# State-space scan: the exponents of a unit as one product over 24 rows, four heads' exponentials as one instruction in PSUM

**Profile.** The page is one execution under the profiler, slowest core; times in us unless marked ns, Lnnn a source line. Parts: engine busy times, 40 slices in busy tenths (PEclk is TensorE's granted clock), DMA queues, the critical chain, the costliest instruction groups (busy, mean ns, idle before and its releaser), DMA issues.

```text
span 1615.7 us, 25691 instructions; the slowest of 8 cores (1605.3 to 1615.7 us)
## 1 busy us (share of the span) xinstructions
PE 1409.0 (87%) x8866; PEld 735.8 (46%) x8866; DVE 661.7 (41%) x1311; ACT 647.3 (40%) x1460; POOL 205.3 (13%) x202
## 2 busy tenths in 40 slices
PE   3689999999977888698888997798668999999997
PEld 3344444444434454444444445445443444444444
DVE  2411112111466564756665328715855221221124
ACT  2811111100666465536776146536737111111035
POOL 1110111110112120211111102004000000000000
PEclk9799999999988999899999999999988999999998
DMA  9939766695476861353333512010404333334503
GB/s 227 150 40 126 104 92 91 82 114 54 46 89 84 126 105 27 51 66 47 47 47 53 73 32 41 2 27 1 54 1 53 50 51 49 43 33 49 54 1 157
DMA packets 186706, 106.61 MB, mean 66 GB/s; under 512 B 77629, under 2 KB 183382, under 8 KB 186582
## 3 DMA queue, kind: packets, MB, share of 16 engines
q0 software_dynamic: 172320, 85.24, 42.3%
q1 hardware_dynamic: 14262, 19.73, 3.8%
HBM read 179.70 MB, written 10.49 MB: 118 GB/s over the span
## 4 chain that ended last, share of the span: by engine, by line
PE 70%; DVE 10%; ACT 7%; issue 7%; DMA 4%; SPq 1%; POOL 1%; DVEq 0%; ACTq 0%; POOLq 0%
PE PS L491 64%; DVE SB L1366 2%; DMA SB<-ffn_w_in 2%; ACT SB L1027 2%; DMA SB<-xin 2%; DVE SB L1377 2%; DVE SB L1405 1%; PE PS L507 1%; PE PS L761 1%; DMA y<-SB 1%; DVE SB L1159 1%; DVE SB L1281 1%; SPq L1640 1%; POOL SB L1567 1%; ACT SB L961 1%
## 5 line engine op out<-in xcount | busy, mean ns | idle before, releaser
L491 PE MATMUL PS<-SB 128*128 128x512 bf16 (+4 forms) x6140 | 1161.9, 348 | 60.1 <-DVE SB L1425 14.5
L491 PEld LDWEIGHTS PS<-SB 128*128 128x128 bf16 x6140 | 540.9, 100 | 654.1 <-issue 102.0
L1172 DVE TENSOR_TENSOR SB<-SB,PS 128x512 bf16<-128x512 f32 x132 | 90.5, 687 | 371.8 <-PE PS L491 363.4
L919 ACT ACTIVATE SB<-PS 128x512 f32<-128x512 f32 x132 | 78.5, 597 | 376.6 <-PE PS L491 376.5
L1165 DVE SCALAR_TENSOR_TENSOR SB<-PS,SB 128x512 f32<-128x512 f32 x96 | 71.7, 751 | 212.8 <-PE PS L491 212.8
L1027 ACT ACTIVATE SB<-PS,SB 128x128 f32<-128x128 f32 x384 | 108.4, 374 | 29.3 <-DVE SB L1405 25.5
L893 ACT ACTIVATE SB<-SB 128x512 bf16<-128x512 f32 x96 | 53.3, 618 | 160.9 <-DVE SB L1165 160.9
L1540 POOL DMA_DIRECT2D SB<-ffn_w_in x44 | 38.7, 885 | 466.5 <-PE PS L491 364.2
L1405 DVE TENSOR_TENSOR SB<-SB 128x512 bf16<-128x512 f32 x96 | 66.8, 706 | 20.8 <-ACT SB L1027 20.0
L1159 DVE TENSOR_TENSOR SB<-SB 128x512 f32<-128x512 f32 x96 | 60.8, 687 | 28.0 <-ACT SB L899 27.7
L1540 POOL DMA_DIRECT2D SB<-w_in x52 | 46.2, 898 | 188.2 <-PE PS L491 188.2
(11 more groups left out here) (149 smaller groups left out, 1148.4 us busy)
## 6 DMA issues: line engine op xcount, KB each, us to landing
SB<-ffn_w_in POOLq DMA_DIRECT2D x44, 512.0 KB, 8.2
SB<-w_mod POOLq DMA_DIRECT2D x18, 1024.0 KB, 13.5
SB<-ffn_w_out POOLq DMA_DIRECT2D x16, 704.0 KB, 8.4
SB<-w_in POOLq DMA_DIRECT2D x16, 512.0 KB, 8.0
SB<-w_in POOLq DMA_DIRECT2D x8, 1024.0 KB, 9.6
SB<-w_out POOLq DMA_DIRECT2D x8, 1024.0 KB, 9.7
SB<-xin SPq DMA_DIRECT2D x12, 512.0 KB, 20.2
SB<-w_in POOLq DMA_DIRECT2D x24, 256.0 KB, 6.5
```

Of the source, the lines that this page charges most:

```text
L491: ins = e.matmul(out, lhsT, rhs, start=(i == 0), stop=(i == last))
L919: e.activation(tmp[n % 3], banks.of("g", i, b, jj, t), AF.Silu).then_inc(*inc("sgt", i, b, jj, t))
L1172: e.tensor_tensor(actT[:, 2 * b + jj, t * 512:(t + 1) * 512], tmp[n % 3], banks.of("u", i, b, jj, t), ALU.mult).then_inc(*inc("actT", i, b ...
```

**Old kernel.**

| | us |
|---|---|
| time, median of 3 | 1726.57 |
| time, lowest and highest of the 3 | 1620.52, 1740.68 |
| the profiled execution's own time | 1617.26 |
| its span, slowest core (the 8 cores: 1605.3 to 1615.7) | 1615.7 |
| TensorE matmul busy (x8866) | 1409.0, 87% |
| VectorE busy (x1311) | 661.7, 41% |
| ScalarE busy (x1460) | 647.3, 40% |
| GpSimd busy (x202) | 205.3, 13% |

**Task.**

```python
def _ssd_scan(x, dt, a, bm, cm, h0):
    ...
    cum = jnp.cumsum(dt * a, axis=2)
    causal = jnp.tril(jnp.ones((CHUNK, CHUNK), bool))[None, None, :, :, None]
    seg = cum[:, :, :, None, :] - cum[:, :, None, :, :]
    decay_ts = jnp.exp(jnp.where(causal, seg, -jnp.inf))
    scores = jnp.einsum('bcthn,bcshn->bctsh', cm, bm) * decay_ts * dt[:, :, None, :, :]
    y_intra = jnp.einsum('bctsh,bcshp->bcthp', scores, x)
    ...
```

**Patch.** A unit's exponents become one product over 24 rows. Twelve rows carry the source's term of the four heads (minus the running sum plus log dt), twelve the target's running sum; each term is split into three bf16 parts, and selector rows of ones stand on the other side. To get them, VectorE writes the sums of a group to a zeroed f32 tile (three copies of each), TensorE transposes it (four transposes of 128x128 for four chunks), ScalarE copies the result to SBUF, and VectorE then splits the parts and writes the selectors and the masked targets (21 instructions for four chunks). In the loop, TensorE does the mask product and one product of 24 rows by 512 columns; ScalarE does one exponential of 128x512 without a bias, PSUM to the same PSUM; VectorE reads PSUM where it read SBUF. The bank of a unit is now released by the multiplication on VectorE and no longer by the exponential. A table of 12 columns is loaded for the selectors, and some tiles lie elsewhere (left out here).

```diff
@@ -128,6 +128,18 @@
                            (ident, d1F, triF, d1B, triB, d2F, d2B, ones, tri2, (triF - 1) * 30000.0, (triB - 1) * 30000.0)], axis=1)
 
 
+def host_rows():
+    r = np.arange(128) % 32
+    i, h = (r % 12) // 4, r % 4
+    src, tgt = (r < 12), (r >= 12) & (r < 24)
+    out = [-1.0 * (i >= 1), -1.0 * (i >= 2), src, tgt]
+    out += [tgt & (h == b) for b in range(4)] + [src & (h == b) for b in range(4)]
+    return np.stack([np.asarray(o, np.float32) for o in out], axis=1)
+
+
 def program(table):
...
@@ -252,6 +265,8 @@
         dskH = bcT[:, 88:92].bitcast(BF16)
         dskL = bcT[:, 92:100]
         snwT = bcT[:, 100:108]
+        part1, part2, as_src, as_tgt = (bcT[:, 108 + n:109 + n] for n in range(4))
+        tgt_of, src_of = ([bcT[:, o + b:o + b + 1] for b in range(4)] for o in (112, 116))
         REF = 64
         D1b = [cstb[:, 128:256], cstb[:, 384:512]]
         TRIb = [cstb[:, 256:384], cstb[:, 512:640]]
...
                 self.ssacc = (MA if is2d else MM).take(2 * NCK, F32, 256)
+                if is2d:
+                    MM.off = MM_ph + 9216
                 self.dskD = spare.take(2 * 4 * 128, BF16).rearrange("p (n j f) -> p n j f", n=2, j=4)
+
+                self.sums = view(sb, MA.base + o_front, NCK * 128, F32).rearrange("p (c q r) -> p c q r", c=NCK, q=4)
+                self.sumsT = view(sb, MM.base + MM_ph + (5120 if is2d else 7168), NCK * 128, F32)
+                self.e_src = self.afT
+                if is2d:
+                    self.e_tgt = [MM.take(512, BF16) for _ in range(3)] + [MA.take(512, BF16) for _ in range(3)]
+                    self.e_tgt += [cst[:, 128 + 256 * n:384 + 256 * n].bitcast(BF16) for n in range(2)]
+                else:
+                    MA.off = o_front + 20480
+                    self.e_tgt = [MA.take(512, BF16) for _ in range(4)]
 
                 MA.off = o_set[1]
                 self.yT = MA.take(8 * NT, BF16).rearrange("p (j t) -> p j t", j=8)
@@ -690,6 +716,13 @@
                 if g > 0:
                     ssd_cum(M, g)
                     ssd_project(M, g, [(j, tl) for j in range(6) for tl in range(NTL)])
+                e.wait_ge(*at("sums", w, g, 1))
+                for c4 in range(NCK // 4):
+                    bk = begin("xr", w, g, c4)
+                    for cc in range(4):
+                        ins = e.transpose(bk[:, cc * 128:(cc + 1) * 128],
+                                          M.sums[:, c4 * 4 + cc].rearrange("p q r -> p (q r)"), identF)
+                    ins.then_inc(*inc("f_xr", w, g, c4))
                 for j in range(6):
                     e.wait_ge(*at("pad", w, g, j, NTL - 1))
                     e.wait_ge(*at("diag", w, g, j))
@@ -729,16 +762,11 @@
 
                 def st_A(u):
                     c, d, half = u
-                    c0 = d * 16 + 8 * g + 4 * half
                     bb = begin("bb", w, g, u, bank=M.units.index(u) % 2)
                     e.matmul(bb.rearrange("p (h t) -> p h t", h=4), identB, negm[d], start=True, stop=False)
-                    for h4 in range(4):
-                        o_ = bb[:, h4 * 128:(h4 + 1) * 128]
-                        e.matmul(o_, M.dtah[:, c, c0 + h4:c0 + h4 + 1].to_broadcast([128, 128]), TRIb[d],
-                                 start=False, stop=False)
-                        ins = e.matmul(o_, M.dtal[:, c, c0 + h4:c0 + h4 + 1].to_broadcast([128, 128]), TRIb[d],
-                                       start=False, stop=(h4 == 3))
-                    ins.then_inc(*inc("f_bb", w, g, u))
+                    q = 2 * d + half
+                    e.matmul(bb, M.e_src[32 * q:32 * q + 24, c * 128:(c + 1) * 128], M.e_tgt[c][32 * q:32 * q + 24, :],
+                             start=False, stop=True).then_inc(*inc("f_bb", w, g, u))
 
                 def from_states(c):
                     gc = slice(c * 128, (c + 1) * 128)
@@ -771,6 +799,7 @@
                                                M.B_tok[:, c, :], start=True, stop=True)
                             ins.then_inc(*inc("f_rec", w, g, si, d, i))
 
+                e.wait_ge(*at("e_tgt", w, g, NCK // 4 - 1))
                 st_A(M.units[0])
                 st_A(M.units[1])
                 for ui, u in enumerate(M.units):
@@ -1000,6 +1029,9 @@
                 if g > 0:
                     ssd_cum(M, g)
                     ssd_pad(M, g, [(j, tl) for j in range(6) for tl in range(NTL)])
+                for c4 in range(NCK // 4):
+                    e.wait_ge(*at("f_xr", w, g, c4))
+                    e.copy(M.sumsT[:, c4 * 512:(c4 + 1) * 512], banks.of("xr", w, g, c4)).then_inc(*inc("xr", w, g, c4))
                 for j in range(6):
                     ci = M.conv_channel(g, j)
                     for tl in range(NTL):
@@ -1020,13 +1052,8 @@
                 def exps(ui, u):
                     c, d, half = u
                     e.wait_ge(*at("f_bb", w, g, u))
-                    if ui >= 2:
-                        e.wait_ge(*at("scr", w, g, M.units[ui - 2]))
-                    for h4 in range(4):
-                        hh = half * 4 + h4
-                        ins = e.activation(M.T_eL[ui % 2][:, h4, :], banks.of("bb", w, g, u)[:, h4 * 128:(h4 + 1) * 128],
-                                           AF.Exp, bias=M.SM[:, d, 0, c, hh:hh + 1])
-                    ins.then_inc(*inc("eL", w, g, u))
+                    bb = banks.of("bb", w, g, u)
+                    e.activation(bb, bb, AF.Exp).then_inc(*inc("eL", w, g, u))
 
                 def store_states(i):
                     for si, d, c, on in M.steps(i):
@@ -1314,14 +1341,46 @@
 
             def ssd_cum(M, g):
                 n8 = M.NCK * 8
+                e.memset(M.sums, 0.0).then_inc(*inc("sums", M.w, g, 0))
+                e.wait_ge(*at("sums", M.w, g, 0))
+                e.wait_ge(*at("lndt", M.w))
+                part3 = lambda a: a.unsqueeze(2).to_broadcast([128, M.NCK, 3, 4])
                 for d in range(2):
                     cl = slice(d * 16 + 8 * g, d * 16 + 8 * g + 8)
+                    cum = f8(banks.of("cum", M.w, g, d)[:, 0:n8])
                     e.wait_ge(*at("f_cum", M.w, g, d))
-                    e.wait_ge(*at("lndt", M.w))
-                    e.scalar_tensor_tensor(M.SM[:, d, 0], f8(banks.of("cum", M.w, g, d)[:, 0:n8]), -1.0, M.dta[:, :, cl],
-                                           ALU.mult, ALU.add).then_inc(*inc("ncum", M.w, g, d))
+                    for half in range(2):
+                        e.tensor_copy(M.sums[:, :, 2 * d + half, 12:24].rearrange("p c (i h) -> p c i h", i=3),
+                                      part3(cum[:, :, 4 * half:4 * half + 4]))
+                    e.scalar_tensor_tensor(M.SM[:, d, 0], cum, -1.0, M.dta[:, :, cl], ALU.mult, ALU.add) \
+                        .then_inc(*inc("ncum", M.w, g, d))
+                    e.wait_ge(*at("ncum", M.w, g, d))
+                    for half in range(2):
+                        ins = e.tensor_copy(M.sums[:, :, 2 * d + half, 0:12].rearrange("p c (i h) -> p c i h", i=3),
+                                            part3(M.SM[:, d, 0, :, 4 * half:4 * half + 4]))
+                    if d == 1:
+                        ins.then_inc(*inc("sums", M.w, g, 1))
                     e.wait_ge(*at("wend", M.w, g, d))
                     e.tensor_tensor(M.SM[:, d, 2], M.SM[:, d, 2], M.dt[:, :, cl], ALU.mult).then_inc(*inc("wdt", M.w, g, d))
+
+            def ssd_exponents(M, g, c4):
+
+                w, cs = M.w, slice(c4 * 512, (c4 + 1) * 512)
+                x, src = M.sumsT[:, cs], M.e_src[:, cs]
+                e.wait_ge(*at("xr", w, g, c4))
+                for n, part in ((0, part1), (1, part2)):
+                    if n:
+                        e.wait_ge(*at("xp", w, g, c4, n - 1, 1))
+                    e.tensor_copy(src, x).then_inc(*inc("xp", w, g, c4, n, 0))
+                    e.wait_ge(*at("xp", w, g, c4, n, 0))
+                    e.scalar_tensor_tensor(x, src, part, x, ALU.mult, ALU.add).then_inc(*inc("xp", w, g, c4, n, 1))
+                e.wait_ge(*at("xp", w, g, c4, 1, 1))
+                e.tensor_scalar(src, x, as_src, as_tgt, ALU.mult, ALU.add)
+                for cc in range(4):
+                    for b in range(4):
+                        ins = e.tensor_scalar(M.e_tgt[c4 * 4 + cc][:, b * 128:(b + 1) * 128], x[:, cc * 128:(cc + 1) * 128],
+                                              tgt_of[b], src_of[b], ALU.mult, ALU.add)
+                ins.then_inc(*inc("e_tgt", w, g, c4))
 
             def ssd(M, g):
                 w, NCK, NTL = M.w, M.NCK, M.NTL
@@ -1334,6 +1393,8 @@
                 for j in range(2, 6):
                     ssd_diag(M, g, j)
                 for c in range(0, NCK, 2):
+                    if c % 4 == 0:
+                        ssd_exponents(M, g, c // 4)
                     e.wait_ge(*at("f_xt0", w, g, c))
                     e.tensor_copy(M.x_tok[:, c, :], banks.of("xt0", w, g, c).bitcast(BF16)[:, 0:512]) \
```

(21 more changed lines are left out.)

**Predicted.** VectorE was taken as busiest in the unit loops (12.71 of 16 us), TensorE as the bound where the transposes are added (47.96 of 50). Sum: 1620 - 3 + 4 + 7 = 1628 us, range 1605 to 1660.

**Outcome.** Change in run time: +2.4%.

The changed kernel took 1684.98 us in the median of four executions, the kernel before 1710.72 us in its four; since some executions of either kernel fall into a slower state of the chip, several per cent longer, every comparison here goes by the others: 1657.1 and 1658.37 us after, 1620.52 us before. The ratio is 1.0241 with a 95% interval of 1.0218 to 1.0263, so the change made the kernel 2.4% slower.

What follows compares the result with a forecast made beforehand.

Steps and rivals of the forecast that it cites:

- the speed of the two matmuls: Unit loops, between products u and u+2: two matmuls, about 0.6 us with their way to PSUM, within 1.4 us.
- a gain of 3 us in the loops: All unit loops: shorter ScalarE and TensorE work, mostly taken back by the later bank release, leaves 3 us gained.
- the shorter work would be taken back there: Unit loops: VectorE frees the bank, so refilling takes 1.4 us, about the same as the exponentials of u+2 before.
- The preparation: Outside the unit loops' products: 4 us added on TensorE by transposes, 7 us by late loop starts and a fuller VectorE.
- the added work of VectorE: Preparing the sums for six sets of four chunks: some 47 us on VectorE, most hidden under the z projection.
- The way to the slower side: VectorE preparation ahead of the x copies TensorE's banks await: nearly all 47 us show, about 1665 us; slower by over 2%: 0.16.

**Why the prediction was wrong.**

Forecast were 1628 us, within 2%; measured were 1657 to 1658 us, 2.4% slower than before. The main cause of the outcome is that TensorE was granted 1.2 GHz for much of the loops once a unit's second product ran over 24 of 128 rows, in a kernel in which the change had also put TensorE's products onto the path between two uses of an exponent bank. With both taken out together (exponential into SBUF tiles with the bank freed by it, second product over 128 rows) the kernel took 1625.6 instead of 1657 to 1658 us, and the four loops 192.4 instead of 223.1 us. The length of a late chunk (four units) of w = 1 shows how the two act together; the kernel before took 6.89 us for one at full clock, and 197.5 us for the loops:

| late chunk of w = 1, us (four loops, us) | bank freed by VectorE's product | bank freed by the exponential |
|---|---|---|
| second product over 24 rows, chunk at half clock | 8.30 (223.1) | 7.23 (203.7) |
| second product over 128 rows, chunk at full clock | 7.00 (204.1) | 6.35 (192.4) |

The loops of the lower row ran at full clock only in part (granted clock 0.71 to 0.94), so their sums hold some of the loss by the clock as well.

**The step that failed: the speed of the two matmuls.** The prediction saw that a bank would now be freed by VectorE's product, put two matmuls (0.6 us), an exponential and the handovers at 1.4 us, "about the same" as the old exponentials, and so expected a gain of 3 us in the loops. At full clock that holds: with a 128-row second product VectorE's product ended at 1171.48 us and the next exponential at 1172.90, 1.42 us later, and a late chunk took 7.00 us against 6.89 (in the loops of w = 0 5.6 against 5.8). But the sum took the speed of the matmuls from the kernel before, whose loops ran at 0.94 to 0.98 of 2.4 GHz, and had no term for the clock. With the change the loops ran at 0.57 to 0.69, at 1.2 GHz throughout the late chunks of w = 1. A mask product there lasted 0.58 us instead of 0.38, the time from the first matmul to the exponential was 1.22 instead of 0.69 us (about 0.1 of that is the later start of a 24-row product, seen at full clock too), the path 1200.63 - 1198.68 = 1.95 us instead of 1.4, and a chunk 8.30 us. The loops took 25.6 us more than before, where 3 us less were forecast. The page "TensorE: Matmul & The Clock Gate" of the Trainium skill, section "What's actually happening", says that full clock is earned by recent activity of the array and that the throttled level is the default; the trace agrees in direction, with work taken out of the loops and the clock down from 0.94 to 0.60 in the first of them.

**What the release cost.** At full clock it left the chunks about as long as before; it used up what the shorter exponential gave. With the bank freed by the exponential a chunk took 6.35 us instead of 7.00, at half clock 7.23 instead of 8.30. That the shorter work would be taken back there is what the prediction had said. TensorE's program also issues the two products of the unit after next ahead of the products with x, so that these wait as well: VectorE waited 0.99 us in a chunk for one of them at full clock, in place of 0.87 us for the exponentials before. Another order of these products, or a third bank, was not tried.

**The clock and the second product.** With the four low-part products of each unit left out of the kernel before, which leaves the 1024 columns of the changed one, all over 128 rows, the clock was 0.78 to 0.95 in the loops and the kernel took 1619.6 us, 0.13% more. With the 24-row product replaced by one of the mask over 128 rows in the changed kernel it was 0.74 to 0.90, and the time 1636.5 us (one execution). With the 24-row product it was 0.57 to 0.69. That this product is what brought the low clock is shown; which property of it does so is not: with the rows the data changed too, and so did the short pause before it (0.31 instead of 0.22 us from start to start at full clock, because its weight load does not run under the matmul before it). Together they are worth 19.0 us of loops.

**Neither half alone.** With the bank freed by the exponential alone, the clock stayed at 0.61 to 0.71 and the loops fell to 203.7 us (1637.8 us in all): a slow TensorE off that path costs less, but half clock is still worth up to 0.88 us a chunk there (7.23 against 6.35), counting what the 24-row product costs by itself. With the eight old products of a unit run once more on top of the change, the clock rose to 0.82 to 0.90 and the loops still took 225.5 us (1660.5 us in all), since the added 0.43 us stood on the path: 1.24 us at full clock, as long as 1.22 at half.

**The preparation.** Forecast were 11 us of cost, 4 on TensorE and 7 from a fuller VectorE; with it left out, a kernel otherwise the same took 15.1 us less. The mechanism was right and the size about a quarter too small. The prediction put the added work of VectorE at some 47 us, and in the profiles VectorE is busy 50.4 us more (712.1 against 661.7); most of it hid behind TensorE. The way to the slower side that the prediction named, all 47 us showing for 1665 us, is near the measured time but is not what happened. That its range of 1605 to 1660 us holds the measured time is luck for the same reason: nothing in it stood for the clock.

**What the change gains.** Without the preparation, with the exponential into SBUF and the second product over 128 rows, the loops took 187.9 us and the kernel 0.67% less than before (0.9933). That kernel leaves out the sums, so it shows what the shorter work is worth and not a kernel to be had. The sum from about 1619 us: -9 for the shorter work, +15 for the preparation, +32 for the bank path and the second product with its clock, which gives 1657. The prediction had +11 for the preparation and -3 for the shorter work and the bank path together, and nothing for the clock.

**What to carry to other kernels.**

Before a result is exponentiated in place in PSUM, ask who frees the bank: if it is the bottleneck engine instead of the one before it, everything that refills the bank moves onto the path, at whatever clock TensorE then has. Where a change takes work out of TensorE in a stretch in which it already has pauses, price the remaining matmuls at 1.2 GHz as well as at 2.4, and do it both for those on the path and for those beside it: here half clock and the 24-row product made a chunk of 7.00 us 1.30 us longer where the products stood on the path, and one of 6.35 us 0.88 us longer where they did not. Putting work back to raise the clock does not help if it is put on that path. Saving columns by a product over few rows is not free even if the instruction count falls from nine to two.

**What the runs showed of the hardware.**

- In loops of the same instructions and columns the granted clock was 0.60 with one of two products over 24 rows, and 0.74 with both over 128 (first loop of w = 0); in the last loop of w = 1 it was 0.68 and 0.86. How much of it is due to the rows, to the data and to the pause ahead of such a product stays open.
- In the last loop of the changed kernel the granted clock was 1.00 for 27.03 us, while VectorE also updated the states, and 0.50 for the 47.5 us after it. In the kernel before it was 0.97 over the whole of that loop.
- A 24-row product after a 128-row one started 0.31 us after it, a 128-row one 0.22, both at 2.4 GHz and 512 columns. The weight load of the 24-row product started together with its own matmul (1150.56 us), 0.31 us into the matmul before it; between two 128-row products the load began 0.01 us after the first matmul's start (1174.30 and 1174.29).
- Exponentials of 128x512 from PSUM into the same PSUM bank took 584 ns, four pieces of 128x128 from PSUM to SBUF 1.14 us. VectorE's product took 685 ns from PSUM and 695 from SBUF.
